# Reciprocal roots of the gMLP branch on GpSimd, and one square on ScalarE instead of VectorE

### What does this kernel compute?

```python
def rms_norm(x, g):
    y = x * lax.rsqrt(jnp.mean(x * x, axis=-1, keepdims=True) + EPS)
    return y * g

def layer_norm(x, g, b):
    mu = jnp.mean(x, axis=-1, keepdims=True)
    var = jnp.mean(jnp.square(x - mu), axis=-1, keepdims=True)
    return (x - mu) * lax.rsqrt(var + EPS) * g + b

h = rms_norm(x, n_pre_mix)
z = h @ w_in
zu, zv, xr, gr = jnp.split(z, [512, 1024, 1536], axis=-1)
# gMLP group, chunks of 128 tokens, 4 heads
u = gelu(zu)
v = layer_norm(gelu(zv), ln_v_g, ln_v_b)
s = einsum('htp,bnphd->bnthd', tril(w_s), v) + b_s
y_g = rms_norm(u * s, g_out_gmlp)
# RG-LRU group: conv, two gates, a scan over all tokens before
y_r = rms_norm(gelu(gr) * scan(...), g_out_lru)
y = concatenate([y_g, y_r]) @ w_out
```

### Which lines change?

Three roots of the gMLP (of the block's input, of the variance of `v`, of the mean square of `u * s`) are made on POOL, by an add of eps and a power of -0.5. ACT keeps a Copy of the first one's sum out of PSUM, and folds the 1/512 of the third one's mean into its squares. `g_square` moves from DVE to ACT, to the end of its step. In POOL's list the roots stand among the DMA issues, whose order in the step changes for the later tiles.

```diff
+        mhalf = gst[:, 28:30]          # memset to -0.5
@@ pool_prog
+            def power(dst, src, done):
+
+                powers[0] += 1
+                e.tensor_scalar(out=dst, in0=src, scalar1=EPS, scalar2=None, op0=ALU.add).then_inc(g_pw, 1)
+                e.wait_ge(g_pw, powers[0])
+                e.tensor_tensor(out=dst, in0=dst, in1=mhalf, op=ALU.pow).then_inc(done, 1)
+
+            def g_rstd(j):
+                e.wait_ge(g_sl, j + 1)
+                power(gs[:, 2 * (j % 2):2 * (j % 2) + 2], gs[:, 2 * (j % 2):2 * (j % 2) + 2], g_sr)
+
+            def g_vrstd(j):
+                e.wait_ge(g_bn, 4 * j + 4)
+                if j:
+                    e.wait_ge(g_ws, 2 * j)
+                power(rv, mv.rearrange("p (n two) -> p n two", two=2)[:, :, 1], g_vr)
+
+            def g_yrstd(j):
+                e.wait_ge(g_ys, 2 * j + 2)
+                if j:
+                    e.wait_ge(g_yb, 2 * j)
+                power(yr2, ysum, g_yr)
@@ for t in range(3, NS)
-                x_tile(t)
+                if t < N_PRE + 2:
+                    x_tile(t)
+                j1, j2 = g1(t - 3), g2(t - 3)
+                if j1 is not None:
+                    g_rstd(j1)
+                if j2 is not None:
+                    g_vrstd(j2)
+                if t >= N_PRE + 2:
+                    x_tile(t)
+                if 7 <= t < 13:
+                    xg_tile(t - 5)
+                if j2 is not None:
+                    g_yrstd(j2)
...
-                if 7 <= t < 13:
-                    xg_tile(t - 5)
@@ act_prog
+            def g_square(j):
+                e.wait_ge(g_x[j % 2], 16 * (j // 2 + 1))
+                if j:
+                    e.wait_ge(g_st, j)
+                else:
+                    e.wait_ge(k_xn, KC)
+                A(flat(sqg), flat(xg[j % 2]), AF.Square).then_inc(g_sq, 1)
...
-            def g_rstd(j):
+            def g_mean(j):
...
-                scale_by_exp(d, ps[6][:, 0:2], g_sl, j + 1, -0.5).then_inc(g_sr, 1)
+                A(d, ps[6][:, 0:2], AF.Copy).then_inc(g_sl, 1)
...
-            def g_vrstd(j):
...
-                scale_by_exp(rv, mv.rearrange("p (n two) -> p n two", two=2)[:, :, 1], g_vl, j + 1, -0.5).then_inc(g_vr, 1)
...
-                A(junk, gu[...], AF.Square, accum_out=ysum[...]).then_inc(g_ys, 1)
-
-            def g_yrstd(j):
...
-                A(yr2, ysum, AF.Ln, scale=1.0 / 512.0, bias=EPS).then_inc(g_yl, 1)
-                e.wait_ge(g_yl, j + 1)
-                A(yr2, yr2, AF.Exp, scale=-0.5).then_inc(g_yr, 1)
+                A(junk, gu[...], AF.Square, scale=512.0 ** -0.5, accum_out=ysum[...]).then_inc(g_ys, 1)
@@ ACT's step
                 if j1 is not None:
-                    g_rstd(j1)
-                if j2 is not None:
-                    g_vrstd(j2)
+                    g_mean(j1)
...
                 if j2 is not None:
                     g_ysq(2 * j2)
                     g_ysq(2 * j2 + 1)
-                    g_yrstd(j2)
                 tanh(t + 1, 0)
...
                 tanh(t + 1, 1)
+                if g1(t + 1) is not None:
+                    g_square(g1(t + 1))
@@ dve_prog
-                TT(flat(sqg), flat(xg[j % 2]), flat(xg[j % 2]), ALU.mult).then_inc(g_sq, 1)
...
-                if g1(t + 1) is not None:
-                    g_square(t + 1 - 4)
```

More of the change, by code:

```diff
@@ L249, in build_program @@
             sem("g_ln"), sem("g_ws"))
-        g_sp, g_y, g_ys, g_yl, g_yr, g_yb, g_tr, g_te = (sem("g_sp"), sem("g_y"), sem("g_ys"), sem("g_yl"), sem("g_yr"),
+        g_sp, g_y, g_ys, g_pw, g_yr, g_yb, g_tr, g_te = (sem("g_sp"), sem("g_y"), sem("g_ys"), sem("g_pw"), sem("g_yr"),
                                                          sem("g_yb"), sem("g_tr"), sem("g_te"))
@@ L420, in x_tile @@
                             in_=xs_d[2 * t:2 * t + 2].rearrange("s p c -> p s c")).then_inc(l_x[t % 2], 16)
+            powers = [0]
+            def power(dst, src, done):
[16 more added lines that the diff above has]
+                power(yr2, ysum, g_yr)
             def h1_add(n):
@@ L436, in pool_prog @@
             e.memset(ones1, 1.0)
+            e.memset(mhalf, -0.5)
             e.memset(obig, 1.0)
@@ L1043, in g_gelu @@
                 A(gv[b % 2], p[:, 512:1024], AF.Gelu_apprx_tanh, scale=r).then_inc(g_ge, 1)
-            def g_vrstd(j):
-                e.wait_ge(g_bn, 4 * j + 4)
-                if j:
-                    e.wait_ge(g_ws, 2 * j)
-                scale_by_exp(rv, mv.rearrange("p (n two) -> p n two", two=2)[:, :, 1], g_vl, j + 1, -0.5).then_inc(g_vr, 1)
             def g_ysq(b):
@@ L1055, in g_ysq @@
                 if b % 2 == 0 and b:
-                    e.wait_ge(g_yl, b // 2)
-                A(junk, gu[(b // 2) % 2][:, 512 * (b % 2):512 * (b % 2) + 512], AF.Square, accum_out=ysum[:, b % 2:b % 2 + 1]).then_inc(g_ys, 1)
-            def g_yrstd(j):
-                e.wait_ge(g_ys, 2 * j + 2)
-                if j:
-                    e.wait_ge(g_yb, 2 * j)
-                A(yr2, ysum, AF.Ln, scale=1.0 / 512.0, bias=EPS).then_inc(g_yl, 1)
-                e.wait_ge(g_yl, j + 1)
-                A(yr2, yr2, AF.Exp, scale=-0.5).then_inc(g_yr, 1)
+                    e.wait_ge(g_yr, b // 2)
+                A(junk, gu[(b // 2) % 2][:, 512 * (b % 2):512 * (b % 2) + 512], AF.Square, scale=512.0 ** -0.5, accum_out=ysum[:, b % 2:b % 2 + 1]).then_inc(g_ys, 1)
             def g_tev(j):
@@ L1467, in g_moments @@
                 if b >= 2:
-                    e.wait_ge(g_vl, b // 2)
+                    e.wait_ge(g_vr, b // 2)
                     e.wait_ge(g_ln, b - 1)
```

### What did one profiled run look like?

One profiled execution on the slowest core, in us unless ns is written; L12 is line 12 of the kernel. 1 busy time (PEld: TensorE's weight loads), 2 busy tenths in 40 slices (PEclk: granted clock), 3 DMA queues, 4 the chain that ended last, 5 costly groups with the idle time before them and its releaser, 6 DMA issues.

```text
span 1327.6 us, 22390 instructions; the slowest of 8 cores (1317.1 to 1327.6 us)
## 1 busy us (share of the span) xinstructions
PE 1158.8 (87%) x8529; PEld 826.6 (62%) x8529; DVE 750.1 (57%) x999; ACT 749.8 (56%) x1115; POOL 48.5 (4%) x80
## 2 busy tenths in 40 slices
PE   3677799989988887768799997979999999999996
PEld 1232344444444434446688886868888888888885
DVE  2779888989999878676555655213131322323131
ACT  3766678888878756876557675323333342423322
POOL 1001000000000000000000101000000000000000
PEclk9778889999999988899999999989999999999998
DMA  9546556325540522259659797951010101101000
GB/s 285 127 81 147 93 105 118 80 48 117 107 96 1 85 43 48 32 120 162 147 103 170 120 173 121 166 88 64 1 64 2 64 1 64 39 27 64 1 33 33
DMA packets 18505, 114.29 MB, mean 86 GB/s; under 512 B 2272, under 2 KB 2656, under 8 KB 11616
## 3 DMA queue, kind: packets, MB, share of 16 engines
q0 software_dynamic: 10944, 62.66, 29.4%
q1 hardware_dynamic: 7456, 50.19, 11.6%
HBM read 133.56 MB, written 33.55 MB: 126 GB/s over the span
## 4 chain that ended last, share of the span: by engine, by line
PE 56%; DVE 15%; ACT 14%; issue 9%; DMA 4%; DVEq 0%; ACTq 0%; SPq 0%; POOLq 0%
ACT mem L950 13%; PE pmem L924 12%; PE pmem L906 10%; PE pmem L909 10%; PE pmem L548 7%; DVE mem L1351 5%; DVE mem L1359 4%; DMA mem<-w_down 3%; PE pmem L542 3%; DVE mem L1436 3%; PE pmem L659 3%; PE pmem L818 2%; PE pmem L617 2%; ACT L950 2%; DVE mem L1355 2%
## 5 line engine op out<-in xcount | busy, mean ns | idle before, releaser
L950 ACT ACTIVATE mem<-pmem 128x512 f32<-128x512 f32 (+7 forms) x258 | 186.9, 745 | 382.6 <-PE pmem L909 194.2
L1359 DVE SCALAR_TENSOR_TENSOR mem<-mem 128x512 f32<-128x512 f32 (+4 forms) x472 | 315.9, 737 | 144.8 <-ACT mem L950 138.0
L950 ACT ACTIVATE mem<-mem 128x512 f32<-128x512 f32 (+7 forms) x342 | 291.7, 892 | 37.5 <-DVE mem L1359 10.2
L950 ACT ACTIVATE mem<-pmem,mem 128x256 f32<-128x256 f32 (+1 forms) x352 | 176.6, 578 | 72.3 <-PE pmem L818 32.0
L1351 DVE TENSOR_TENSOR mem<-mem,pmem 128x512 bf16<-128x512 f32 (+1 forms) x96 | 69.6, 731 | 248.8 <-ACT mem L950 242.2
L1351 DVE TENSOR_TENSOR mem<-mem 128x1024 f32<-128x1024 f32 (+3 forms) x93 | 150.2, 1629 | 84.3 <-ACT mem L950 82.7
L906 PE MATMUL pmem<-mem 128*128 128x256 bf16 x1408 | 182.5, 273 | 0.0
L909 PE MATMUL pmem<-mem 128*128 128x256 bf16 x1408 | 182.5, 273 | 0.0
L548 PE MATMUL pmem<-mem 128*128 128x512 bf16 x640 | 160.7, 409 | 20.2 <-DVE mem L1351 20.2
L924 PE MATMUL pmem<-mem 128*128 128x256 bf16 x1408 | 158.9, 275 | 6.8 <-DMA mem<-w_down 6.8
L924 PEld LDWEIGHTS pmem<-mem 128*128 128x128 bf16 x1408 | 138.9, 99 | 24.3 <-issue 7.0
(11 more groups left out here) (79 smaller groups left out, 752.7 us busy)
## 6 DMA issues: line engine op xcount, KB each, us to landing
h1d<-mem POOLq DMA_DIRECT2D x16, 1024.0 KB, 9.0
mem<-h1d SPq DMA_DIRECT2D x16, 1024.0 KB, 4.9
mem<-xs POOLq DMA_DIRECT2D x13, 1024.0 KB, 9.5
outp<-mem SPq DMA_DIRECT2D x16, 512.0 KB, 2.7
mem<-xs SPq DMA_DIRECT2D x6, 1024.0 KB, 20.4
mem<-w_uvg SPq DMA_DIRECT2D x3, 2048.0 KB, 11.9
mem<-w_gate POOLq DMA_DIRECT2D x8, 704.0 KB, 17.1
mem<-w_up POOLq DMA_DIRECT2D x8, 704.0 KB, 16.9
```

The costliest lines, as they stand in the source:

```text
L950: return e.activation(out=out, in_=in_, func=func, **kw)
L1359: return e.scalar_tensor_tensor(out=out, in0=a, scalar=s, in1=b, op0=op0, op1=op1)
```

### What were the times without the change?

| | |
|---|---|
| median of 3 runs (lowest to highest) | 1324.4 us (1322.31 to 1324.96) |
| the profiled execution's own time, its span on the slowest core | 1329.14 us, 1327.6 us |
| span of all cores | 1317.1 to 1327.6 us, granted clock 0.949 to 0.957 |
| busy over the span | PE 1158.8, DVE 750.1, ACT 749.8, POOL 48.5 us |
| busy in the 40 us from 340 to 380 us | PE 35.29, DVE 38.87, ACT 33.61, POOL 1.66 us |
| table loads of ACT over the span | 83, mean 1283 ns |

### Did it help?

About level: a run takes 0.15% less time than it did.

The changed kernel takes 1322.96 us (median; the kernel before beside it 1324.93 us). The ratio is 0.9985 with a 95% interval of 0.9979 to 0.9992: faster by 0.15%, some 2.0 us. Run once more in a later session it took 1323.52 us beside 1324.47 us (0.9973 to 1.0036).

A forecast was written before the change was run, and what follows sets the result against it. The prediction took PE and DVE each to bound a loop of the step, DVE tightest; shedding the square and ACT's third root should gain 8 x 0.8 = 6.4 us, giving 1318.5 us, range 1312 to 1326 us.

The forecast's parts named there:

- eight steps of 0.8 us: gMLP steps, 180 to 460 us: PE and DVE each bound a loop, gain settles near 0.8 us a step, 6.4 us.
- the root of the variance must be there when DVE scales its weights, 8.6 us after the projection's start ... no wait: Each step: ACT's copy done 5 to 6 us after projection's start, four POOL operations under 0.7 us each, DVE not waiting.
- strongest way to the other side: POOL's power takes 2 us or more, DVE waits 2 us each step, ending near 1331 us; slower had chance 0.12.
- what DVE and ACT shed pays only together: In the steps: DVE sheds 1.22 us, PE's list gets about 0.65 us earlier without ACT's third root; gain needs both.
- the table loads: ACT, each step: two loads where four were, the second ahead of the decay, not behind the clamp (1.28 us delay).
- the square's price on ACT: The square moved to ACT costs it about 1.86 us a step, where ACT has idle time.
- the later stages take nothing back: Behind the eight steps nothing works against the gain, so the 6.4 us should reach the kernel's end.

### Why the prediction missed the size

The forecast was 1318.5 us, 5.9 us under the 1324.4 us known then (its own sum, eight steps of 0.8 us, gives 6.4 us); measured were 2.0 us less. The time lies in the stated range of 1312 to 1326 us, but that range also held no change at all, and the gain is a third of the forecast one.

**The main cause of the outcome.** DVE shed eight squares (1.22 us each, 9.8 us) and got a new wait, for the variance's root on POOL: 8.7 us on four cores and 9.9 us on the other four, in six steps, up to 2.27 us each. With that root alone put first in POOL's list, nothing else changed, the waits were gone and the kernel took 1318.68 us, 0.9944 of before (0.9921 to 0.9967), where the changed kernel has 0.9985 (0.9979 to 0.9992). Over eight steps, from DVE's fourth 12-column copy (one opens each step) to its twelfth, that order cost 5.8 us: 267.1 us with the root third, 261.3 us with it first, 269.2 us in the kernel before. The rest of the waits hid others, of DVE for PE's spatial product.

**The step that failed: "the root of the variance must be there when DVE scales its weights, 8.6 us after the projection's start ... no wait".** Its two estimates of when the root comes were near. In one step of core 7 ACT's copy was foreseen 5 to 6 us after the projection's start and was done after 5.6 us (309.62 to 315.23); POOL's four operations were foreseen under 0.7 us each and took 0.60, 0.72, 0.22 and 0.71 us, 2.6 us from the first's start to the last's end. The root was thus ready 8.4 us after the projection's start, and 8.6 us in the next step, where the last two took 0.40 and 1.00 us. What was wrong is the deadline. The 8.6 us came from a step in which the projection had waited for DVE's eviction, so that both started together. DVE's list does not wait for that projection until its second eviction; where PE starts the projection late, DVE asks sooner, measured from it. In that step of core 7, with a block of keys ahead of the projection, DVE's eviction ended at 306.65 and the projection started at 309.62, 3.0 us later; DVE wanted the root 6.3 us after that start and waited 2.21 us. In the next step, without the keys, the lag was 0.8 us, DVE wanted it after 8.1 us, and waited 0.67 us. With a budget of 8.6 us and a need of 8.4 to 8.6 us there was no room for either. The prediction's own figures left none: 5 to 6 us and up to four times 0.7 us make 7.8 to 8.8 us.

**The order in POOL's list.** The prediction counted four operations behind ACT's copy. Two of them and the DMA issue had no need to be ahead of the variance's root: its input was ready before the projection had even ended. It named late roots as its strongest way to the other side, but through a slow power (2 us or more). The power was quick, 0.7 to 1.0 us in the steps with a wait; its place was late. Whether the DMA issue or the input's root held it more was not tried apart; by the rows of core 7 the input's root did, since POOL sat 0.83 us idle behind the issue until ACT's copy came.

**Right: what DVE and ACT shed pays only together.** The prediction had PE (through its wait for ACT) and DVE each bound the step. With the square moved and all roots left on ACT the eight steps' stretch went from 269.2 to 266.5 us; with the roots on POOL, the waits for them gone, but the square on DVE it stayed at 269.6 us; with both it fell to 261.3 us, 7.9 us or 0.99 us a step. So each part alone was worth 2.7 us and nothing in that stretch, and together 7.9 us. The undisturbed medians of the whole time, each against the kernel before beside it, tell the same: 1.1 us less with the square alone, 0.4 us more with the roots alone and no waits for them, 7.0 us less with both (1318.0 against 1325.0 us). The 2.7 us of the square alone did not all reach the end: the three steps behind the stretch took 118.8 us, 114.4 us before, for a reason that stays open. The forecast of 0.8 us a step was near what the change holds without its wait. That it is these two engines' lists that bound the step is read from their waits; no run took the third root's loads off ACT alone.

**Right: the table loads.** Two loads a step are left of four (83 to 69 in all). One stands behind the square and ahead of the decay (at 310.93 us in the step of core 7), none between ACT's wait for DVE's clamp of the decay and the gain made from it. PE's second gates, which had waited 0.9 to 1.1 us for ACT in each step with a third root, wait no longer. From the load at 326.42 us to the one at 343.17 us ACT's gelu, copies, squares and tanh ran with no load between. The Trainium skill (ScalarE activation tables: per-element evaluation and per-set limits, "Table sets in the compiler and the runtime") says that the back end places the loads per block by the greedy longest run; that stretch without a load agrees with it.

**Right: the square's price on ACT.** Foreseen as 1.86 us, measured 1.93 us. Its side effect was left out of the sum: it and the 1.28 us load come ahead of ACT's decay and so may delay the copy that POOL's list waits for. With the square back on DVE, DVE's waits for POOL were 4.1 us on most cores instead of 8.7 to 9.9 us; part of that is also that DVE then came later, and the two were not told apart.

**Right: the later stages take nothing back.** Behind the 12-column copy that opens DVE's last step the rest took 797.1 us before and 797.3 us after (medians of the eight cores).

### What carries over to other kernels?

A deadline belongs to the engine that sets it: before work moves to an idle engine, read when each step's consumer is free, by its own list, in the step where it runs furthest ahead, and not from one step where two engines happened to start together. In an in-order list a result that is wanted first must stand first; here two operations and a DMA issue ahead of it cost 5.8 of the 7.9 us that the change could save in eight steps, though POOL was busy for only 48.7 us of the 280 us from 180 to 460 us. And a saving on each of two engines that bound a loop together may be worth little alone: 2.7 us and nothing in eight steps here, 7.9 us together.

### What did the runs show of the hardware?

The same add and power of 128x2 elements on POOL took 0.22 and 0.71 us where DVE stood idle, and up to 2.28 and 2.56 us beside long operations of DVE with two inputs in SBUF. With the variance's root put first in POOL's list, in one step of core 7, its add ran from 307.12 to 309.25 beside DVE's bf16 square (306.88 to 309.17), its power from 309.40 to 311.94 beside an f32 operation of DVE (309.09 to 311.37). DVE's operations were not slowed: 2.29 and 2.28 us, as in the kernel before. The add ends 0.08 us behind DVE's operation, the power 0.57 us behind it, which looks as if POOL could finish only once DVE was through. The Trainium skill (SBUF — State Buffer, "SBUF: two separate sides") calls the port pair that the two engines share an exclusive lock, held for a whole instruction, also against a DVE operation with two inputs in SBUF; these rows agree to within 0.14 us, by which each operation ended sooner than its own time (0.22 and 0.71 us) behind DVE's end. It did no harm there, for the root still came 1.8 us early, but a POOL operation's time depends in these rows on what DVE does beside it.
